# Attention of an encoder layer on eight cores: column-tiled value matmuls, softmax sums on VectorE, two key tiles per background step

**Profiler page.** How to read it: one execution, slowest core, us unless ns; L and a number is a source line. 1 busy time by engine, 2 the same in 40 slices (tenths; PEclk the granted TensorE clock), 3 DMA queues, 4 the chain that set the end, 5 groups by cost and what they waited for, 6 DMA issues and landing times.

```text
span 2728.2 us, 35159 instructions; the slowest of 8 cores (2718.4 to 2728.2 us)
## 1 busy us (share of the span) xinstructions
PE 2435.8 (89%) x11464; PEld 1015.0 (37%) x11464; DVE 1022.1 (37%) x1729; ACT 1258.5 (46%) x1787; POOL 433.9 (16%) x415
## 2 busy tenths in 40 slices
PE   3689899998998989996998898998999898998897
PEld 2223334333443334343432433443334343343343
DVE  4322343244334443345432424333433334333443
ACT  4457553375435553363454364336543465335311
POOL 3201211120111111120211110111111120111111
PEclk8799999999998999998998899998999999998899
DMA  7516979752334323263324242334323241334232
GB/s 186 102 27 160 208 176 214 188 186 77 123 106 153 137 93 126 98 213 104 109 93 101 68 164 75 116 112 137 120 84 115 95 170 72 114 112 171 85 143 92
DMA packets 81760, 342.64 MB, mean 126 GB/s; under 512 B 5936, under 2 KB 24496, under 8 KB 54576
## 3 DMA queue, kind: packets, MB, share of 16 engines
q1 hardware_dynamic: 74672, 295.75, 30.8%
q0 software_dynamic: 6912, 44.65, 10.3%
HBM read 338.89 MB, written 46.14 MB: 141 GB/s over the span
## 4 chain that ended last, share of the span: by engine, by line
PE 77%; ACT 7%; DVE 6%; issue 5%; DMA 3%; POOL 1%; DVEq 0%; ACTq 0%; POOLq 0%; SPq 0%
PE ps L268 76%; ACT Fm L282 2%; ACT PT L282 2%; ACT Fb L282 1%; DMA h<-xT 1%; DVE Fm L285 1%; DVE oT L285 1%; DMA wsc<-wbuf 1%; ACT U L296 1%; DMA cs<-rope 1%; DMA wbuf<-wst 0%; DVE U L285 0%; PE ps L659 0%; DVE h L285 0%; DVE xst L755 0%
## 5 line engine op out<-in xcount | busy, mean ns | idle before, releaser
L268 PE MATMUL ps<-n,wbuf 128*128 128x512 bf16 x3616 | 865.9, 387 | 48.0 <-DVE U L285 19.5
L268 PE MATMUL ps<-U,wbuf 128*128 128x512 bf16 (+1 forms) x3456 | 816.5, 378 | 19.0 <-DVE U L288 6.9
L282 ACT ACTIVATE PT<-ps 128x1024 bf16<-128x1024 f32 x512 | 522.2, 1020 | 580.0 <-PE ps L268 579.9
L268 PEld LDWEIGHTS ps<-n,wbuf 128*128 128x128 bf16 x3616 | 354.9, 99 | 490.4 <-issue 97.2
L268 PEld LDWEIGHTS ps<-U,wbuf 128*128 128x128 bf16 x3456 | 340.0, 99 | 424.0 <-issue 37.8
L285 POOL TENSOR_TENSOR U<-Fm 128x512 bf16<-128x512 f32 x192 | 214.5, 1117 | 992.3 <-ACT Fm L282 543.2
L268 PE MATMUL ps<-PT,V 128*128 128x512 bf16 x1024 | 326.9, 402 | 14.5 <-ACT PT L282 8.5
L268 PE MATMUL ps<-qb,kT 64*128 64x512 bf16 x1024 | 205.6, 397 | 44.2 <-ACT PT L282 44.0
L285 DVE TENSOR_TENSOR Fm<-ps,rst 128x512 f32<-128x512 f32 x128 | 88.5, 692 | 388.2 <-PE ps L268 388.1
L285 POOL TENSOR_TENSOR SQ<-h 128x512 bf16<-128x512 f32 x96 | 99.8, 1040 | 748.8 <-DVE h L285 674.3
L292 DVE TENSOR_SCALAR Fm<-ps 128x512 f32<-128x512 f32 x128 | 88.5, 691 | 285.0 <-PE ps L268 284.6
(11 more groups left out here) (91 smaller groups left out, 1785.4 us busy)
## 6 DMA issues: line engine op xcount, KB each, us to landing
wbuf<-wsc SPq DMA_DIRECT2D x154, 1024.0 KB, 4.9
wbuf<-wsc SPq DMA_DIRECT2D x56, 768.0 KB, 4.5
wbuf<-wst POOLq DMA_DIRECT2D x33, 1024.0 KB, 15.6
h<-xT SPq DMA_DIRECT2D x22, 1024.0 KB, 8.3
wsc<-wbuf SPq DMA_DIRECT2D x22, 1024.0 KB, 15.1
outT<-h SPq DMA_DIRECT2D x16, 1024.0 KB, 4.8
xs<-xT SPq DMA_DIRECT2D x10, 1024.0 KB, 8.6
cs<-rope SPq DMA_DIRECT2D x16, 512.0 KB, 6.6
```

What stands on the lines that cost most here:

```text
L268: S.op("pe", lambda e: e.matmul(out, lhsT=lhsT, rhs=rhs, start=start, stop=stop), reads, writes)
L282: S.op("act", lambda e: e.activation(out=out, in_=in_, func=func, **kw), reads, writes)
```

**Old kernel.**

| what | value |
|---|---|
| time, median of 3 runs | 2738.62 us (2736.82 to 2743.29) |
| profiled execution | 2729.77 us, span 2728.2 us (slowest core; the cores 2718.4 to 2728.2) |
| TensorE (PE) busy | 2435.8 us, 89% |
| ScalarE (ACT) busy | 1258.5 us, 46% |
| VectorE (DVE) busy | 1022.1 us, 37% |
| GpSimd (POOL) busy | 433.9 us, 16% |
| mean granted TensorE clock | 0.951 on the slowest core |

**Task.**

```python
def gqa_block_attention(q, k, v):            # 8 query heads, 2 kv heads, head size 64, 2048 keys
    sc = einsum(q, k) * HEAD_DIM ** -0.5
    p = softmax(sc, axis=-1)
    return einsum(p, v)
# per layer (one layer), h is (16, 2048, 1024) fp32
n1 = rmsnorm(h, g_mix)
q, k, v, u, gates = split(n1 @ w_in)         # q, k get a per-head rmsnorm and a rotary embedding
a = gqa_block_attention(q, k, v) @ w_attn_up
p = (multiscale_pool(u) @ pool_w * pool_scale) @ w_pool_up
h = h + (sig(g_a) * a + sig(g_p) * p) @ w_out
h = h + cross_attention(rmsnorm(h, g_cross), rmsnorm(mem, g_mem))   # 4 heads of 256, 256 memory tokens
h = h + square(relu(rmsnorm(h, g_ffn) @ w_ff1)) @ w_ff2
return rmsnorm(h, g_final)
```

**Patch.**

- Value matmuls: V loses its columns of ones (192 to 128 columns per tile). The two heads of a key tile are two matmuls with 64 stationary columns each, which write partitions 0 to 63 and 64 to 127 of one bank (4).
- Softmax sums: VectorE adds the exponentials of all key tiles into an fp32 accumulator of 1,024 columns in SBUF; the last sum is written as bf16, and `finish` sums it over the partitions with two matmuls against ones, then divides.
- A background step is two key tiles: four score matmuls into banks 0 to 3, two exponentials, four value matmuls, two VectorE sums. The credits asked for are about doubled.
- Foreground results rotate over banks 5, 6 and 7. The squares for the norms are kept in U or n2, and their eight matmuls are emitted in one go.
- Cross-attention has two bursts of background steps in place of four, and three foreground banks in place of four.

```diff
-        V = sb("V", [128, 16, 192], BF16)
+        V = sb("V", [128, 16, 128], BF16)
-        PT = sb("PT", [128, 2, 2, 512], BF16)
+        PT = sb("PT", [128, 4, 2, 512], BF16)
...
-        mset = [[4, 5, 6]]
+        MAIN = [5, 6, 7]
...
-        def attn_gen(c, sbanks=(0,)):
-            def s_exp(i):
-                for e_ in range(2):
-                    mm(ps[:, sb0 + e_, :], kT[e_ * 64:(e_ + 1) * 64, kt * 128:(kt + 1) * 128],
-                       qb[e_ * 64:(e_ + 1) * 64, ch, :], True, True, [("kT", kt // 4), ("q", ch)], [PS(sb0 + e_)])
-                act(PT[:, r, :, :], ps[:, sb0:sb0 + 2, :], AF.Exp, [PS(sb0), PS(sb0 + 1)], [("PT", r)], scale=0.125)
-            def pv(i):
-                for e_ in range(2):
-                    mm(ps[:, 2 + e_, :], V[:, kt, e_ * 64:e_ * 64 + 128], PT[:, r, e_, :], kt == 0, kt == 15,
-                       [("V", kt // 4), "Vones", ("PT", r)], [PS(2 + e_)])
+            def s_exp(n):
+                ch, k0 = n // 8, n % 8 * 2
+                for a in range(2):
+                    for e_ in range(2):
+                        mm(ps[:, 2 * a + e_, :], kT[e_ * 64:(e_ + 1) * 64, (k0 + a) * 128:(k0 + a + 1) * 128],
+                           qb[e_ * 64:(e_ + 1) * 64, ch, :], True, True, [("kT", k0 // 4), ("q", ch)], [PS(2 * a + e_)])
+                for a in range(2):
+                    r = n % 2 * 2 + a
+                    act(PT[:, r, :, :], ps[:, 2 * a:2 * a + 2, :], AF.Exp, [PS(2 * a), PS(2 * a + 1)], [("PT", r)], scale=0.125)
+            def pv(n):
+                k0 = n % 8 * 2
+                for a in range(2):
+                    r = n % 2 * 2 + a
+                    for e_ in range(2):
+                        mm(ps[e_ * 64:(e_ + 1) * 64, PVB, :], V[:, k0 + a, e_ * 64:(e_ + 1) * 64], PT[:, r, e_, :],
+                           k0 + a == 0, k0 + a == 15, [("V", k0 // 4), ("PT", r)], [PS(PVB)])
+                r = n % 2 * 2
+                if k0 == 0:
+                    tt("dve", acc, PT[:, r, :, :], PT[:, r + 1, :, :], ALU.add, [("PT", r), ("PT", r + 1)], ak)
+                else:
+                    tt("dve", acc, acc, PT[:, r, :, :], ALU.add, ak + [("PT", r)], ak)
+                    if k0 < 14:
+                        tt("dve", acc, acc, PT[:, r + 1, :, :], ALU.add, ak + [("PT", r + 1)], ak)
+                    else:
+                        tt("dve", accb, acc, PT[:, r + 1, :, :], ALU.add, ak + [("PT", r + 1)], [rk])
+            def finish(ch):
+                b = mbank()
+                for e_ in range(2):
+                    mm(ps[e_ * 64:(e_ + 1) * 64, b, :], ones_bf[:, 0:64], accb[:, e_, :], True, True, ["ones", rk], [PS(b)])
+                act(rc, ps[:, b, :], AF.Ln, [PS(b)], [rk])
+                act(rc, rc, AF.Exp, [rk], [rk], scale=-1.0)
+                tt("dve", oT[:, ch, :], ps[:, PVB, :], rc, ALU.mult, [PS(PVB), rk], [("oT", ch)])
+            for n in range(32):
+                if n + 1 < 32:
+                    s_exp(n + 1)
+                pv(n)
+                if n % 8 == 7:
+                    yield max(c[n // 8] * 0.6, 8)
+                    finish(n // 8)
+                yield c[n // 8]
...
 class Stat: def add(self, j, delay):
-                later(delay, lambda: self.emit(sq, sk, first, last))
+                if self.n == 8:
+                    later(delay, self.emit)
...
+            def emit(self):
+                b = mbank()
+                for j in range(8):
+                    mm(ps[:, b, :], ones_bf[:], self.sq(j), j == 0, j == 7, [self.sk(j), "ones"], [PS(b)])
...
-                    stat.add(j, 14 if j < 7 else 8)
+                    stat.add(j, 9)
...
-            burst(1)
             x_trans(2)
-            burst(2)
+            burst(1)
             x_pv(2)
             x_trans(3)
-            burst(2)
+            burst(1)
...
-        set_bg(attn_gen(3.0, (0, 4)))
-        mset[0] = [6, 7]
+        set_bg(attn_gen(6.0))
...
-                    c = [22.0, 15.0, 15.0, 15.0] if s > 0 and tb == 0 else 13.4
+                    c = [44.0, 30.0, 30.0, 30.0] if s > 0 and tb == 0 else 26.0
...
-                    set_bg(chain(rest(), q_gen(0, 9), attn_gen(7.2)), 12)
+                    set_bg(chain(rest(), q_gen(0, 9), attn_gen(14.4)), 12)
```

More of the change, by code:

```diff
@@ L20, in __init__ @@
         self.ops = []
+        self.live = set()
     def op(self, eng, fn, reads=(), writes=()):
@@ L25, in op @@
         r = [k for k in reads if not isps(k)]
+        if eng != "pe":
+            self.live.difference_update(k[1] for k in reads if isps(k))
         self.ops.append(dict(eng=eng, fn=fn, r=tuple(r), w=tuple(w), dma=None))
@@ L201, in build_core @@
         PR = sb("PR", [128, 2, 256], F32)
-        SQ = sb("SQ", [128, 3, 512], BF16)
+        PN2 = sb("PN2", [128, 4, 256], BF16)
         SQb = sb("SQb", [128, 8, 256], BF16)
-        SQk = sb("SQk", [128, 512], BF16)
         rst = sb("rst", [128, 512], F32)
@@ L298, in copy @@
                 S.op(eng, lambda e: e.tensor_copy(out=out, in_=in_), reads, writes)
-        rot = dict(f=0, sq=0, pt=0, m=0, g=0, w=0)
+        rot = dict(f=0, m=0, g=0)
         def nextrot(name, n):
@@ L316, in Fpair @@
             return k
-        def SQs():
-            k = nextrot("sq", 3)
-            return SQ[:, k, :], ("SQ", k)
-        mset = [[4, 5, 6]]
+        MAIN = [5, 6, 7]
         def mbank():
-            return mset[0][nextrot("m", len(mset[0]))]
-        STAT = 7
+            for _ in range(3):
+                b = MAIN[nextrot("m", 3)]
+                if b not in S.live:
+                    S.live.add(b)
+                    return b
+            raise AssertionError("no bank whose result has been read")
         def gbank():
@@ L406, in rope_mm @@
                    kc == 0, kc == 7, [wkey] + n1k(tb, kc), [PS(b)])
-            act(SQk[:], ps[:, b, :], AF.Square, [PS(b)], ["SQk"])
+            act(PT[:, 0, 0, :], ps[:, b, :], AF.Square, [PS(b)], [("PT", 0)])
         def rope_rest(b, b2, gcol, gscol, dst, dstkey):
@@ L411, in rope_rest @@
             k0, k1, kr = ("Fb", 0), ("Fb", 1), ("Fb", 2)
-            mm(ps[:, b2, :], bd_bf[:], SQk[:], True, True, ["SQk", "bd"], [PS(b2)])
+            mm(ps[:, b2, :], bd_bf[:], PT[:, 0, 0, :], True, True, [("PT", 0), "bd"], [PS(b2)])
             act(rt, ps[:, b2, :], AF.Ln, [PS(b2)], [kr], bias=EPS, scale=1.0 / 64.0)
@@ L464, in v_stage @@
                        kc == 0, kc == 7, ["wbg", ("n1", t0 // 256, kc)], [PS(b)], units=0.4)
-            o = V[:, tb * 4:tb * 4 + 4, :].rearrange("p t (a d) -> p t a d", d=64)[:, :, 0:3:2, :]
-            copy("act", o, ps[:, b, :].rearrange("p (t a d) -> p t a d", t=4, d=64), [PS(b), "Vones"], [("V", tb)])
+            copy("act", V[:, tb * 4:tb * 4 + 4, :].rearrange("p t d -> p (t d)"), ps[:, b, :], [PS(b)], [("V", tb)])
         def kv_mm(tb):
@@ L527, in build_core @@
         ups_done = [True]
-        def attn_gen(c, sbanks=(0,)):
-            items = [(ch, kt) for ch in range(4) for kt in range(16)]
-            r_of = {}
-            def s_exp(i):
-                ch, kt = items[i]
-                sb0 = sbanks[i % len(sbanks)]
-                for e_ in range(2):
-                    mm(ps[:, sb0 + e_, :], kT[e_ * 64:(e_ + 1) * 64, kt * 128:(kt + 1) * 128],
-                       qb[e_ * 64:(e_ + 1) * 64, ch, :], True, True, [("kT", kt // 4), ("q", ch)], [PS(sb0 + e_)])
-                r = nextrot("pt", 2)
-                r_of[i] = r
-                act(PT[:, r, :, :], ps[:, sb0:sb0 + 2, :], AF.Exp, [PS(sb0), PS(sb0 + 1)], [("PT", r)], scale=0.125)
-            def pv(i):
-                ch, kt = items[i]
-                r = r_of[i]
-                for e_ in range(2):
-                    mm(ps[:, 2 + e_, :], V[:, kt, e_ * 64:e_ * 64 + 128], PT[:, r, e_, :], kt == 0, kt == 15,
-                       [("V", kt // 4), "Vones", ("PT", r)], [PS(2 + e_)])
[L549 to L559, removed]
@@ new lines, in build_core, with attn_gen @@
+        PVB = 4
+        def attn_gen(c):
+            c = c if isinstance(c, list) else [c] * 4
+            acc, ak = Fb[:, 0:2, :], [("Fb", 0), ("Fb", 1)]
+            rc, rk = Fb[:, 2, :], ("Fb", 2)
+            accb = Fb[:, 2, :].bitcast(BF16).rearrange("p (a n) -> p a n", a=2)
+            def s_exp(n):
[24 more added lines that the diff above has]
+            def finish(ch):
+                assert ups_done[0]
+                b = mbank()
+                for e_ in range(2):
+                    mm(ps[e_ * 64:(e_ + 1) * 64, b, :], ones_bf[:, 0:64], accb[:, e_, :], True, True, ["ones", rk], [PS(b)])
+                act(rc, ps[:, b, :], AF.Ln, [PS(b)], [rk])
+                act(rc, rc, AF.Exp, [rk], [rk], scale=-1.0)
+                tt("dve", oT[:, ch, :], ps[:, PVB, :], rc, ALU.mult, [PS(PVB), rk], [("oT", ch)])
@@ L606, in build_core, with __init__ @@
         class Stat:
-            def __init__(self, expo=-0.5):
-                self.n, self.expo = 0, expo
+            def __init__(self, sq, sk, expo=-0.5):
```

(40 more changed lines are left out.)

**Estimate beforehand.** The prediction took TensorE to bound the kernel where the change acts (77% of the chain that ended last). Its sum: 2738.6 less 143 (attention steps) plus 13 (column sums) plus 45 (stalls) makes 2654 us, range 2600 to 2715.

**Outcome.** Change in run time: -3.1%.

The changed kernel takes 2655.6 us (median of four executions, 2651.7 to 2658.8) against 2738.2 us: a ratio of 0.969, interval 0.968 to 0.971, or 83 us less. The profiled execution spans 2657.3 us on its slowest core. The description of the change is wrong in one line: cross-attention has three bursts of one step in place of four bursts, and they cover six key tiles in both kernels.

A forecast was written before the change was run, and what follows sets the result against it.

The forecast's parts named there:

- main term: Self-attention steps on TensorE: two key tiles cost 1.19 us in place of 1.75, 143 us saved over 256 steps.
- running sums: VectorE, self-attention: 480 sums of 1,024 columns at 1.1 to 1.3 us, some 570 us, lifting it to about 60% busy.
- norm sums: Before the cross queries: the norm sums, now all at the end, delay these by about 1 us per block.
- The strongest way to a slower kernel: Value matmuls: column tiles writing one bank do not overlap, only 29 us saved, about 2765 us; chance of slower 0.14.
- Changes of shape: TensorE, into and out of the 64-row pair: each change costs about 0.11 us; three per step of two key tiles.
- Stalls: Sums and exponentials in front of main-bank evacuations, VectorE-bound first attention and delayed cross queries: 45 us lost together.
- column sums: TensorE, self-attention: 32 column sums of 0.43 us each, 13 us lost.
- The first attention: The first, densest attention turns VectorE-bound; no size of its own, counted in the 45 us of stalls.

**Why the prediction was right.**

The kernel became 83 us faster, 2738.2 to 2655.6 us, because TensorE, which sets its pace, spends less time on self-attention: 0.56 us less for every two key tiles. The forecast of 2654 us, in a range of 2600 to 2715, was right in sum and in its main term, and its closeness is in part luck: the running sums cost more than it had, the norm sums gave time back where it had them cost some, and the two nearly cancelled.

- **TensorE's saving, forecast 143 us.** The step of two key tiles was put at 1.19 us in place of 1.75, from the spacing of matmuls in the trace before; the trace after shows 1.195, which is 142 us for 256 steps. The saving has two parts of like size: with the value matmuls at full width alone the kernel took 2709.4 us (54 more), with one key tile per step alone 2713.4 us (58 more), with both 2756.3 and 2761.2 us (101 to 106 more). Less than 143 shows at the end because waits take part of it back: TensorE waited 335 us after the change and 292 to 295 us in each of those three runs.
- **Column tiles side by side.** The strongest way to a slower kernel was that two column tiles writing one bank do not overlap (put at 2765 us; its own terms, 2738.6 less 29 plus 13 plus 45, make 2768). It did not happen: four half-width value matmuls and the change of shape behind them take 0.56 us, four full-width ones 0.87 us.
- **Changes of shape.** Each was priced at 0.11 us. The step with one key tile measures 0.765 us, two make 1.53, against 1.195 for the pair: 0.335 us for three changes, 0.11 each. The Trainium skill, "TensorEngine Tiling (Array Packing)", Key Properties, says that changing the mode drains the array; the trace agrees and gives the price.
- **Stalls, forecast 45 us: mis-sized.** VectorE's 480 running sums take 626 us (448 of 1.308 us and 32 of 1.244; 570 forecast) and its busy share rose to 60% as forecast. Leaving out all but the last sum of each channel block brought 2582.0 us, so the running sums cost 74 us; TensorE's waits were 72 us less, 263 in place of 335. The forecast reckoned with sums in front of the evacuations, and there they are: in cross-attention TensorE waited 6.84 us for a copy behind two sums and eight other VectorE products. It left out that TensorE's column sum at the end of each channel block must wait for the last running sum: 36.0 us of waits, 10.0 without the running sums, beside the column sums' own TensorE time (13 us forecast, 15.0 measured). It also left out the clock: in the 2.2 to 2.4 us after the first three of these waits (3.65 to 3.72 us) TensorE ran at 1.2 GHz in place of 2.4, and the mean granted clock was 0.946 with the running sums and 0.957 without. With one sum at a time in place of two in a row the waits for VectorE were 93 us in place of 165 (138 with the value matmuls at full width and the sums in pairs), so a part of the price seems to lie in the pairs; no run changed them alone.
- **The first attention did not turn VectorE-bound**, against the forecast: VectorE was busy for 99.4 us of its 135.5 (73%), and the pass still became shorter than before, when it took 142.4 us. It was 17 us longer than the 118.1 us that it takes without the running sums, so they did hold it up.
- **Norm sums in one go, forecast as about 1 us lost per block: the wrong sign.** With this part of the change alone on the kernel before, the time fell by 14 to 17 us, to 2719.0 us (ratio 0.994, 0.991 to 0.996). The forecast saw only the later result. The trace shows that the single matmuls, each placed in the main stream, waited 17.8 us for their squares, and 1.0 us when they come together; that this is the cause is argued, since all waits together fell by only 4 us.
- **Waits in cross-attention, not in the forecast.** TensorE's waits for the exponentials of the cross-attention and the gates went from 16.3 to 49.6 us, five of them of 4.2 to 4.4 us in cross-attention, where the kernel before had waited 3.35 to 3.41 us for something else. They stay without the running sums (53.5 us). The three banks, the fewer bursts and the doubled credits were not run alone, so which of them does it stays open.

In sum, by runs and traces: 142 us saved on TensorE's steps and about 17 by the norm sums, 74 lost to the running sums and 15 to the column sums, net 70, against 83 measured. The 13 us between them are not explained: the single prices depend on what else makes TensorE wait and do not add exactly, and three parts of the change have no price of their own.

**What to carry to other kernels.**

Price background work in a TensorE-bound kernel by what it takes out of the main stream, from the last matmul before it to the next after it, not by its own durations: tiles side by side and fewer changes of shape show only there. A sum moved off TensorE is not free because the other engine is half idle: in-order queues put it in front of copies and reductions that TensorE waits for, and here that took back half of the saving. Sums issued one at a time made TensorE wait less for VectorE here than pairs did, though no run shows what that alone is worth. Where small matmuls wait for slow producers inside a busy stream, gather them to the point where all their inputs are ready; here that gave 14 to 17 us.

**What the hardware showed that was not expected.**

- Two column tiles of 128 rows by 64 columns write the two partition halves of one PSUM bank at the same time, at the same rate as two row tiles that write two banks (166.0 and 164.1 us busy for 1,024 matmuls each).
- A VectorE sum of 1,024 columns with both inputs in SBUF takes 1.22 us as a rule and 1.81 us where a GpSimd product of 1.07 us runs beside it (694.63 and 694.97 in the timeline); GpSimd's own took 1.04 us alone. By the Trainium skill, "GPSIMD Engine Reference", Specifications, GpSimd contends with VectorE instructions that have two SBUF inputs; the trace agrees. Here the VectorE sum, which began 0.34 us after GpSimd's, is the one that grew; where a GpSimd product began 0.29 us after a VectorE sum (609.23 and 608.94), the sum kept its 1.21 us and the product took 1.82.
- With all eight cores 87 to 89% busy with matmuls for 2.6 ms, those of 512 columns back to back still started 0.215 us apart on the profiled core, in stretches at a granted clock of 1.00 (642.20 to 646.00).
